# Attention output weights split ahead of the masks, two dead table buffers lent to the weight loads

## The chip, the cores and the metric

The kernel runs on all 8 cores of one Trainium2 chip. Each core computes 128 rows of the output and has five engines, each with its own list of instructions: TensorE (PE), VectorE (DVE), ScalarE (ACT), GpSimd (POOL) and SyncE (SP, which here only issues DMAs). The metric is the device time in microseconds of the slowest core. Lower is better.

## The reference, cut to what matters

One layer of a hybrid encoder on x [1, 1024, 1024], all in fp32:

```python
h = rmsnorm(x, norm_mix_pre)
proj = h @ w_in                                  # split: GLA heads, DSA heads, indexer
gla_out = gla_mixer(...)                         # gated linear attention, 4 heads
dsa_out = dsa_mixer(...)                         # top-256 keys per query by an indexer, softmax, 4 heads
mixed = concat([gla_out, dsa_out]) @ w_out       # [1024] x [1024, 1024]
x = x + rmsnorm(mixed, norm_mix_post)
hf = rmsnorm(x, norm_ffn_pre) @ w_ff1            # [1024, 4096]
x = x + rmsnorm(square(relu(hf)) @ w_ff2, norm_ffn_post)
```

## The kernel before

Each core owns 128 rows of the sequence (its queries) and computes keys, values and state for the 1024 rows it may look at. Every fp32 weight is multiplied in three passes: a weight `w` is split into a rounded high part `hi` (type fp32r) and a low part `lo = w - hi`, and the same is done for the activation, then `hi*hi + hi*lo + lo*hi` is accumulated in PSUM.

**Weight chunks.** Weights come in chunks of 128 x 2048 fp32 (1 MB). Each chunk goes through three steps. SP issues its DMA into a raw buffer (`load`). ACT writes the high part (`high`, line 801) into a slot of the split ring. DVE, or for some chunks POOL, writes the low part (`low`, line 1239 on DVE, line 1095 on POOL). The raw buffer is free again when the low part is written; a slot of the split ring is free when PE has used the chunk that was there. `CHUNKS` is the order of the chunks. `WO0` to `WO3` are the four chunks of `w_out`, used by `mix(0)` to `mix(3)` on PE. The 32 FFN chunks follow, `F1_ga`, `F1_gb`, `F2_ga`, `F2_gb` for the eight groups g, in the order F1_0, F1_1, F2_0, F1_2, F2_1, and so on; the trace prints their tensors as in_F_0a and so on, F1 and F2 alike. FFN chunks have six raw buffers, taken in turn as `FF_RAW_SLOTS` says, and six slots in the split ring (the last two, `more_hi` and `more_lo`, lie over the attention probabilities and need `pv_ready`).

**Order of the work.** There is no scheduler. Each engine has one hand-written list of instructions that runs in order, with waits on semaphores. SP's list is also in order, so a load whose buffer is not free holds up every load behind it.

**The stretch around the change**, in order of time. A search for the 256th best score occupies DVE until 131 us. Then PE makes the last projections and the transposed keys, ACT and DVE split them into `key_hi` and `key_lo`, and PE multiplies queries and keys head by head (`logits`). For each head DVE adds the mask and takes the maximum (`mask_logits`, line 1409), ACT takes the exponential, and DVE divides by the sum (`normalise`, line 1416, releasing `p_norm`). POOL meanwhile makes the low part of the values (`v_lo`, line 1203) and cuts the causal triangle (line 1206). When all four heads are normalised, PE turns the probabilities in eight tiles (`turn_probs`, line 663), ACT and DVE split each tile (`prob_hi`, `prob_lo`), PE makes the gated attention output (lines 675 and 679), ACT sums its squares (line 1003), POOL takes the inverse root (lines 1209, 1210), DVE scales it (`o_gla`, line 1441), PE turns it (line 691) and multiplies probabilities and values (`pv_ready` at the end). Then come `mix(0)` to `mix(3)`. When `mix(3)` is done, ACT squares the sum (line 1023), POOL takes the inverse root, DVE multiplies by the norm weight (line 1469) and makes the matrix `rstd_diag` (line 1472), PE makes the transposed residual (lines 709 and 713, 16 matmul passes each), and the FFN begins. ACT's list has the `high` of the first four FFN chunks ahead of the squares of line 1023, and DVE's list has the four `low` ahead of line 1469.

Of the kernel before, what the change touches and what calls it, by code (L numbers as in the profile page):

```python
# [27 lines left out]
P = 128  # L28
# [26 lines left out]
CHUNK_ELEMS = 2048  # L55
# [39 lines left out]
RAW_X, RAW_GATE = 6, 7  # L95
FF_RAW_SLOTS = (3, 0, 1, 4, 2, 5)
# [3 lines left out]
for _i, _n in enumerate(CHUNKS[FF_FIRST:]):  # L100
    RAW_SLOT[_n] = FF_RAW_SLOTS[_i % 6]
# [11 lines left out]
def width(n):  # L113
    return KT * U0_N if n == "U0" else D if n == "XN3" else CHUNK_ELEMS


def block_program(nc, t_in, out):
    base = ExitStack()
    with base:
# [3 lines left out]
        def region(name, words, *groups):  # L123

            made = []
            for group in groups:
                with ExitStack() as stack:
                    made += [sb_in(stack)(*g) for g in group]
            base.enter_context(nc.sbuf_tensor(name, [P, words], F32))
            return made  # L130
# [25 lines left out]
        (sq, gate, decay, raw_gate, own_t, _, at, x1t_hi, x1t_lo, ht_hi, ht_lo) = region(  # L156
# [4 lines left out]
            [("gap_at", [P, NB, 256]), ("at", [P, KT, 256])],  # L161
            [("x1t_hi", [P, KT, P], F32R), ("x1t_lo", [P, KT, P], F32R), ("ht_hi", [P, 2, 4, P], F32R),
# [75 lines left out]
            raw_in0 raw_in1 raw_in2 raw_in3 raw_in4 raw_in5 raw_in6 raw_in7 w_hi low_v low_g dq_half wo_used f1_half f2_half squared squared_act sums_used  # L238
# [14 lines left out]
        def raw_of(n):  # L253
            r = RAW_SLOT[n]
            return (raw[:, r] if r < RAW_SLOTS else (raw3, raw4, raw5, raw_x, raw_gate)[r - RAW_SLOTS][:])[:, 0:width(n)]
# [13 lines left out]
        def low_done(n):  # L269
            return q["low_v"] if LOW_ON[n] == "V" else q["low_g"], LOW_COUNT[n]  # L270
# [24 lines left out]
        def _(sp):  # L295
# [57 lines left out]
            for n in CHUNKS[FF_FIRST + 1:]:  # L353
                if RAW_BEFORE[n] is None:

                    sp.wait_ge(q["o_t_ready"] if RAW_SLOT[n] == 4 else q["out_ready"], 1)
                load(n)
# [423 lines left out]
        def _(act):  # L781
# [9 lines left out]
            def high(n):  # L791
                act.wait_ge(*raw_landed(n))
                if SLOT_BEFORE[n]:
                    act.wait_ge(*used(SLOT_BEFORE[n]))
                if n == "WO2":
                    act.wait_ge(q["gr_ready"], 1)
                if n == "WO3":
                    act.wait_ge(q["s_ready"], 1)
                if SLOT[n] >= 4 and INDEX[n] < FF_FIRST + 2:
                    act.wait_ge(q["pv_ready"], 1)  # L800
                act.copy(split_of(n)[0], raw_of(n)).then_inc(q["w_hi"], 1)  # L801
# [138 lines left out]
            for t in range(4):  # L940
                scaled(at[:, t, :], ps[:, 4 + t // 2, (t % 2) * 256:(t % 2 + 1) * 256],
                       w_pre[:, t:t + 1]).then_inc(q["at_top_done"], 1)
            for hh in range(2):
                act.wait_ge(q["key_t_ready"], hh + 1)
                act.copy(key_hi[:, hh * HALF:(hh + 1) * HALF], ps[:, hh, :]).then_inc(q["key_hi_done"], 1)
            high("WO0")
# [53 lines left out]
            high("WO1")  # L1000
# [5 lines left out]
            for kt in range(3, NB):  # L1006
                probs_high(kt)
                if kt == 3:
                    high("WO2")
                if kt == 5:  # L1010
                    act.wait_ge(q["o_t_ready"], 1)
                    act.copy(mix_hi[:, 0:4, :], ps[:, 1, :].rearrange("p (k n) -> p k n", k=4)).then_inc(q["mix_hi_done"], 1)
            high("WO3")
# [11 lines left out]
            high(CHUNKS[FF_FIRST + 4])  # L1025
            for k in range(KT):
                act.wait_ge(q["x1t_ready"], k // 2 + 1)
                scaled(x1t_hi[:, k, :], ps[:, X1_BANKS[k // 2], (k % 2) * P:(k % 2 + 1) * P],
                       w_fpre[:, k:k + 1]).then_inc(q["x1t_hi_done"], 1)
# [53 lines left out]
        def _(pool):  # L1083
# [102 lines left out]
            for i, x in enumerate((q_n, q_n, k_n, k_n)):  # L1186
# [20 lines left out]
                               pattern=[[0, 4], [1, P]], channel_multiplier=-1).then_inc(q["attn_masked"], 1)  # L1207
            pool.wait_ge(q["o_sq"], 1)
            link(pool.tensor_scalar(g_ms[:], g_ms[:], 1.0 / GLA_DV, EPS, ALU.mult, ALU.add))
            pool.tensor_tensor(g_ms[:], g_ms[:], half_neg[:, 0:4], ALU.pow).then_inc(q["o_rstd"], 1)  # L1210
            low("WO2")
# [15 lines left out]
        def _(dve):  # L1227
# [170 lines left out]
            link(dve.scalar_tensor_tensor(out=scores[:], in0=scores[:], scalar=-MASK, in1=ties[:], op0=ALU.mult, op1=ALU.add))  # L1398
            for hh in range(2):
                cols = slice(hh * HALF, (hh + 1) * HALF)  # L1400
                dve.wait_ge(q["key_hi_done"], hh + 1)
                dve.tensor_tensor(key_lo[:, cols], ps[:, hh, :], key_hi[:, cols].bitcast(F32), ALU.subtract).then_inc(q["key_lo_done"], 1)
# [14 lines left out]

            mask_logits(0)
# [7 lines left out]
            low("WO0")  # L1426
# [8 lines left out]
            low("WO1")  # L1435
# [20 lines left out]
            low("WO3")  # L1456
# [142 lines left out]
```

## Time and profile before

| | |
|---|---|
| median of 3 runs | 302.11 us (301.46 to 302.42) |
| the profiled execution, its own time | 300.68 us |
| its span on the slowest core (core 1), first to last instruction | 298.9 us |
| spans of the 8 cores | 295.7 to 298.9 us |
| PE busy | 263.6 us, 88% |
| DVE busy | 229.8 us, 77% |
| ACT busy | 177.1 us, 59% |
| POOL busy | 99.2 us, 33% |
| DMA | 61.54 MB, mean 206 GB/s |

The profiled execution lies 1.43 us below the median of the runs; 1.8 us of its own time lie outside the span. Busy shares are means over stages with different limits, so the rows below are read by stage.

### The profile page before, as it was taken

The numbers are of one execution on the slowest core, as the hardware profiler recorded it, in microseconds if no ns is written. First come the engines' busy times: TensorE is split into PE (matmuls) and PEld (weight loads), VectorE is DVE, ScalarE is ACT, GpSimd is POOL, SyncE is SP. The second block draws the span as 40 slices with busy tenths as digits, with TensorE's granted clock in tenths as the row PEclk, the third lists the DMA queues.
The fourth block names the chain that finished last, engine by engine and source line by source line (L and its number), as shares of the span: only waits on it lengthen the run. The fifth ranks groups of instructions, "written<-read, shape, count | busy, mean of one in ns | idle before, by whom it ended". The sixth has DMA issues, their size and how long they took to land.

```text
span 298.9 us, 3768 instructions; the slowest of 8 cores (295.7 to 298.9 us)
## 1 busy us (share of the span) xinstructions
PE 263.6 (88%) x1452; PEld 224.2 (75%) x1452; DVE 229.8 (77%) x301; ACT 177.1 (59%) x220; POOL 99.2 (33%) x77
## 2 busy tenths in 40 slices
PE   0395799999999899998998999379999999999991
PEld 0263799999999889973686878368888888888870
DVE  0599779478999999999469877585699797796742
ACT  3698506577655342112695982764988878777710
POOL 0000056144969997899045350015000000000001
PEclk9999579999999999999999999859999999999998
DMA  6999950021193246989200538999999999999201
GB/s 141 330 323 265 346 205 1 2 89 55 42 296 138 89 143 190 295 260 272 109 2 0 176 111 264 305 325 313 284 327 322 321 348 344 350 339 352 92 0 71
DMA packets 10218, 61.54 MB, mean 206 GB/s; under 512 B 1636, under 2 KB 2008, under 8 KB 3416
## 3 DMA queue, kind: packets, MB, share of 16 engines
q1 hardware_dynamic: 10200, 61.30, 63.6%
q8 instruction: 11, 0.18, 0.2%
q14 instruction: 7, 0.06, 0.1%
HBM read 60.77 MB, written 0.52 MB: 205 GB/s over the span
## 4 chain that ended last, share of the span: by engine, by line
PE 47%; DVE 33%; ACT 8%; DMA 6%; issue 3%; POOL 1%; SPq 0%; DVEq 0%; POOLq 0%; ACTq 0%
DVE junk L1374 14%; PE ps L368 13%; PE ps L369 12%; PE ps L370 12%; DMA raw<-in_F_1b 3%; DMA raw<-in_XT 3%; DVE xt_lo L1243 2%; PE ps L390 2%; DVE key L1382 2%; ACT ring_hi L801 2%; DVE reject L1375 2%; DVE prob L1416 2%; ACT xt_hi L804 1%; PE ps L713 1%; DVE scores L1362 1%
## 5 line engine op out<-in xcount | busy, mean ns | idle before, releaser
L1239 DVE TENSOR_TENSOR ring_lo<-raw,ring_hi 128x2048 fp32r<-128x2048 f32 (+1 forms) x27 | 60.2, 2245 | 18.6 <-ACT ring_hi L801 18.5
L801 ACT CAST ring_hi<-raw 128x2048 fp32r<-128x2048 f32 (+1 forms) x34 | 63.5, 1883 | 13.6 <-DMA raw<-in_U 4.4
L368 PE MATMUL ps<-ring_hi,xt_hi 128*128 128x256 f32 (+1 forms) x152 | 45.4, 299 | 1.4 <-POOL ring_lo L1095 1.4
L369 PE MATMUL ps<-ring_lo,xt_hi 128*128 128x256 f32 (+1 forms) x152 | 44.8, 295 | 0.0
L370 PE MATMUL ps<-ring_hi,xt_lo 128*128 128x256 f32 (+1 forms) x152 | 44.7, 294 | 0.0
L1374 DVE TENSOR_SCALAR_CACHE_REDUCE junk<-scores,key 128x1024 bf16<-128x1024 f32 x32 | 40.9, 1279 | 1.1
L1215 POOL TENSOR_SCALAR stat<-stat 128x1 f32<-128x1 f32 x3 | 3.3, 1111 | 111.0 <-ACT sq_junk L1078 86.9
L1095 POOL TENSOR_TENSOR ring_lo<-raw,ring_hi 128x2048 fp32r<-128x2048 f32 x7 | 32.7, 4682 | 0.5 <-ACT ring_hi L801 0.5
L1239 DVE TENSOR_TENSOR more_lo<-raw,more_hi 128x2048 fp32r<-128x2048 f32 x12 | 27.2, 2289 | 7.1 <-ACT more_hi L801 7.1
L368 PEld LDWEIGHTS ps<-ring_hi,xt_hi 128*128 128x128 f32 x152 | 30.1, 198 | 2.1 <-POOL ring_lo L1095 1.6
L369 PEld LDWEIGHTS ps<-ring_lo,xt_hi 128*128 128x128 f32 x152 | 30.1, 198 | 0.5
L370 PEld LDWEIGHTS ps<-ring_hi,xt_lo 128*128 128x128 f32 x152 | 30.1, 198 | 0.3
L801 ACT CAST more_hi<-raw 128x2048 fp32r<-128x2048 f32 x12 | 22.7, 1909 | 4.2 <-DMA raw<-in_F_0b 3.4
L419 PE MATMUL ps<-xt_hi,ring_hi 128*116 128x512 f32 x16 | 7.4, 461 | 12.4 <-ACT xt_hi L804 12.4
L368 PE MATMUL ps<-ring_hi,x1t_hi 128*128 128x512 f32 x40 | 16.1, 401 | 0.0
L368 PE MATMUL ps<-ak_hi,ring_hi 128*128 128x256 f32 x56 | 16.0, 285 | 0.0
L369 PE MATMUL ps<-ak_lo,ring_hi 128*128 128x256 f32 x56 | 15.8, 283 | 0.0
L370 PE MATMUL ps<-ak_hi,ring_lo 128*128 128x256 f32 x56 | 15.8, 283 | 0.0
L1116 POOL TENSOR_TENSOR rstd<-mean_sq,half_neg 128x8 f32<-128x8 f32 x1 | 3.7, 3686 | 36.4 <-DVE mean_sq L1276 36.4
L368 PE MATMUL ps<-ring_hi,ht_hi 128*128 128x512 f32 x40 | 15.7, 392 | 0.0
L370 PE MATMUL ps<-ring_hi,x1t_lo 128*128 128x512 f32 x40 | 15.6, 391 | 0.0
L369 PE MATMUL ps<-ring_lo,x1t_hi 128*128 128x512 f32 x40 | 15.6, 390 | 0.0
(268 smaller groups left out, 656.7 us busy)
## 6 DMA issues: line engine op xcount, KB each, us to landing
raw<-in_WO SPq DMA_DIRECT2D x4, 1024.0 KB, 5.9
raw<-in_XT SPq DMA_DIRECT2D x3, 1024.0 KB, 8.3
raw<-in_XN SPq DMA_DIRECT2D x3, 1024.0 KB, 5.9
raw<-in_DQ SPq DMA_DIRECT2D x2, 1024.0 KB, 5.4
w_gr<-in_GR SPq DMA_DIRECT2D x2, 1024.0 KB, 8.3
w_gv<-in_GV SPq DMA_DIRECT2D x2, 1024.0 KB, 8.3
raw<-in_F_0a SPq DMA_DIRECT2D x2, 1024.0 KB, 12.9
raw<-in_F_0b SPq DMA_DIRECT2D x2, 1024.0 KB, 7.9
```

The lines of the kernel that those rows point to most:

```text
L368: pe.matmul(out_ap, a_hi, b_hi, start=first, stop=False, skip_group_check=shared)
L369: pe.matmul(out_ap, a_hi, b_lo, start=False, stop=False, skip_group_check=shared)
L370: return pe.matmul(out_ap, a_lo, b_hi, start=False, stop=last, skip_group_check=shared)
L390: m = pe.matmul(ps[:, bank, :], own_t[:, k, :], w[:, i, :], start=(k == 0), stop=(k == KT - 1))
L419: pe.matmul(ps[0:U0_N, hh, :], u_hi[:, k, :], xt_hi[:, k, cols], start=(k == 0), stop=False)
L801: act.copy(split_of(n)[0], raw_of(n)).then_inc(q["w_hi"], 1)
L1095: pool.tensor_tensor(lo, raw_of(n), hi.bitcast(F32), ALU.subtract).then_inc(q["low_g"], 1)
L1239: dve.tensor_tensor(lo, raw_of(n), hi.bitcast(F32), ALU.subtract).then_inc(q["low_v"], 1)
L1243: return dve.scalar_tensor_tensor(out=dst, in0=src, scalar=scale, in1=hi.bitcast(F32), op0=ALU.mult, op1=ALU.subtract)
L1374: link(dve.tensor_scalar(junk[:], scores[:], thr, None, ALU.is_ge, ALU.add, accum_out=count[:]))
L1375: link(dve.tensor_scalar(reject[:], count[:], float(TOPK), bit, ALU.is_lt, ALU.mult))
L1382: lambda: dve.tensor_scalar(key[:], key[:], reject[:], following, ALU.bitwise_xor, ALU.bitwise_xor))
```

## The change

Five edits, all in the order of instructions and in buffers; no arithmetic changes.

1. ACT writes the high parts of `WO0`, `WO1` and `WO2` before `key_hi`, and that of `WO3` where that of `WO1` was.
2. DVE writes the low part of `WO0` before `key_lo`, that of `WO1` before the first mask, that of `WO3` where that of `WO1` was.
3. POOL writes the low part of `WO2` before it waits for the sum of squares (`o_sq`), where it stood behind that step.
4. Two new raw buffers, `raw_own` and `raw_at`, lie over tables that are dead by then (the transposed own rows, and `at`). They take `F1_1a` (once `gv_ready`) and `F1_1b` (once `s_ready`). The other FFN chunks take the old six buffers in another turn, so that eight FFN chunks can be loaded where six could.
5. ACT waits for the low parts of `F1_1a` and `F1_1b` before it writes `x1t_hi` and the first `ht_hi`, which lie over the two lent buffers.

```diff
-FF_RAW_SLOTS = (3, 0, 1, 4, 2, 5)
+RAW_X, RAW_GATE, RAW_OWN, RAW_AT = 6, 7, 8, 9
+FF_RAW_SLOTS = (0, 1, 4, 3, 2, 5)
...
-    RAW_SLOT[_n] = FF_RAW_SLOTS[_i % 6]
+    RAW_SLOT[_n] = (3, 2, RAW_OWN, RAW_AT)[_i] if _i < 4 else FF_RAW_SLOTS[(_i - 4) % 6]
...
             [("gap_at", [P, NB, 256]), ("at", [P, KT, 256])],
+            [("raw_own", [P, CHUNK_ELEMS]), ("raw_at", [P, CHUNK_ELEMS])],
...
-                    sp.wait_ge(q["o_t_ready"] if RAW_SLOT[n] == 4 else q["out_ready"], 1)
+                    sp.wait_ge(q[{4: "o_t_ready", 5: "out_ready", RAW_OWN: "gv_ready", RAW_AT: "s_ready"}[RAW_SLOT[n]]], 1)
                 load(n)
...
@@ ACT
+            for n in ("WO0", "WO1", "WO2"):
+                high(n)
             for hh in range(2):
                 act.wait_ge(q["key_t_ready"], hh + 1)
                 act.copy(key_hi[:, hh * HALF:(hh + 1) * HALF], ps[:, hh, :]).then_inc(q["key_hi_done"], 1)
-            high("WO0")
...
                 probs_high(kt)
-            high("WO1")
+            high("WO3")
             act.wait_ge(q["o_ready"], 1)
...
-                if kt == 3:
-                    high("WO2")
...
-            high("WO3")
             act.wait_ge(q["pv_ready"], 1)
...
             high(CHUNKS[FF_FIRST + 4])
+            act.wait_ge(*low_done(CHUNKS[FF_FIRST + 2]))
...
+                if g == 0:
+                    act.wait_ge(*low_done(CHUNKS[FF_FIRST + 3]))
...
@@ POOL
                                pattern=[[0, 4], [1, P]], channel_multiplier=-1).then_inc(q["attn_masked"], 1)
+            low("WO2")
             pool.wait_ge(q["o_sq"], 1)
...
-            low("WO2")
...
@@ DVE
             link(dve.scalar_tensor_tensor(out=scores[:], in0=scores[:], scalar=-MASK, in1=ties[:], op0=ALU.mult, op1=ALU.add))
+            low("WO0")
...
+            low("WO1")
             mask_logits(0)
...
             normalise(3)
-            low("WO0")
...
                 probs_low(kt)
-            low("WO1")
+            low("WO3")
             probs_low(3)
...
             mix_low(1, 6)
-            low("WO3")
```

On POOL, before, from the sum for the values' low part to the last low part that POOL makes (`ring_lo<-raw,ring_hi` is `WO2`):

```order
L1203 TENSOR_TENSOR v_lo<-kv_n,v_hi 128x1024 [waits masked,v_hi_done]
L1206 AFFINE_SELECT attn_m<-attn_m 128x512 [waits attn_evac]
L1209 TENSOR_SCALAR g_ms<-g_ms 128x4 [waits o_sq]
L1210 TENSOR_TENSOR g_ms<-g_ms,half_neg 128x4 [waits g_chain]
L1095 TENSOR_TENSOR ring_lo<-raw,ring_hi 128x2048 [waits w_hi]
```

The same place on POOL in the change:

```order
L1205 TENSOR_TENSOR v_lo<-kv_n,v_hi 128x1024 [waits masked,v_hi_done]
L1208 AFFINE_SELECT attn_m<-attn_m 128x512 [waits attn_evac]
L1097 TENSOR_TENSOR ring_lo<-raw,ring_hi 128x2048 [waits w_hi]
L1212 TENSOR_SCALAR g_ms<-g_ms 128x4 [waits o_sq]
L1213 TENSOR_TENSOR g_ms<-g_ms,half_neg 128x4 [waits g_chain]
```

The low part of `WO2` now stands directly behind the causal cut and no longer waits for ACT's sum of squares.

On SP, before, the loads from the first FFN chunk on (in_F_0a is `F1_0a`, the second one `F2_0a`):

```order
L306 DMA raw<-in_F_0a 128x2048
L306 DMA raw<-in_WO 128x2048 [waits low_v]
L352 DMA w_fpost<-in_w_fpost 128x1024 [waits key_roped]
L306 DMA raw<-in_F_0b 128x2048 [waits low_g]
L306 DMA raw<-in_F_1a 128x2048 [waits low_v]
L306 DMA raw<-in_F_1b 128x2048 [waits o_t_ready]
L306 DMA raw<-in_F_0a 128x2048 [waits low_v]
L306 DMA raw<-in_F_0b 128x2048 [waits out_ready]
```

And in the change:

```order
L307 DMA raw<-in_F_0a 128x2048
L307 DMA raw<-in_WO 128x2048 [waits low_v]
L353 DMA w_fpost<-in_w_fpost 128x1024 [waits key_roped]
L307 DMA raw<-in_F_0b 128x2048 [waits low_v]
L307 DMA raw_own<-in_F_1a 128x2048 [waits gv_ready]
L307 DMA raw_at<-in_F_1b 128x2048 [waits s_ready]
L307 DMA raw<-in_F_0a 128x2048 [waits low_g]
L307 DMA raw<-in_F_0b 128x2048 [waits low_v]
L307 DMA raw<-in_F_2a 128x2048 [waits o_t_ready]
```

`F1_0b` now waits for the low part of `WO1` (DVE) instead of that of `WO2` (POOL), `F1_1a` for the values' projection (`gv_ready`) instead of the low part of `WO3`, and `F1_1b` for the attention state (`s_ready`) instead of the turned output (`o_t_ready`).

On DVE, before, between the first rows that end the top-256 choice and the first mask (line 1409):

```order
L1398 SCALAR_TENSOR_TENSOR scores<-scores,ties 128x1024
L1402 TENSOR_TENSOR key_lo<-ps,key_hi 128x512 [waits key_hi_done,v_chain]
L1402 TENSOR_TENSOR key_lo<-ps,key_hi 128x512 [waits key_hi_done]
L1403 TENSOR_TENSOR scores<-scores,cap_sb 128x1024
L1409 ISA prob,p_max<-ps,scores 128x1024 [waits logit_ready,mask_ready]
```

And in the change:

```order
L1400 SCALAR_TENSOR_TENSOR scores<-scores,ties 128x1024
L1241 TENSOR_TENSOR ring_lo<-raw,ring_hi 128x2048 [waits w_hi,v_chain]
L1405 TENSOR_TENSOR key_lo<-ps,key_hi 128x512 [waits key_hi_done] x2
L1406 TENSOR_TENSOR scores<-scores,cap_sb 128x1024
L1241 TENSOR_TENSOR ring_lo<-raw,ring_hi 128x2048 [waits w_hi,mask_ready]
L1412 ISA prob,p_max<-ps,scores 128x1024 [waits logit_ready]
```

Two low parts (`WO0`, `WO1`) have moved in, one ahead of `key_lo` and one ahead of the first mask.

## Rows read from the trace of the kernel before

**Rows 1.** Windows of core 1: length, busy time by engine, clock, DMA share, GB/s.

```profile
156.00:164.00 8.00, 6.53 (x32) 5.01 (x32) 7.83 (x13) 4.85 (x9) 4.71 (x3) 1.00 0.00 0
200.00:281.00 81.00, 81.00 (x368) 66.90 (x368) 65.67 (x38) 62.97 (x52) 4.39 (x2) 0.99 0.95 320
```

**Rows 2.** The chain that ended last, 178 to 200: start, length, what.

```profile
178.17 2.21 DVE ring_lo L1239
...
180.77 9.62 DMA raw<-in_F_1b
190.41 1.91 ACT ring_hi L801
...
194.55 1.29 DVE relu_h L1469 x2
...
196.21 3.78 PE ps L713 x16
```

**Rows 3.** Timeline of DVE, 144 to 164: start, length, what, idle before.

```profile
144.09 1.29 DVE L1402 TENSOR_TENSOR key_lo<-ps,key_hi 128x512 fp32r<-128x512 f32 x2 [1.93 <-ACT key_hi L945]
...
148.79 1.23 DVE L1409 CUSTOM_DVE_ANT_0 prob<-ps,scores 128x1024 f32<-128x1024 f32 x1 [2.28 <-PE ps L370]
...
158.73 2.95 DVE L1416 TENSOR_SCALAR prob<-prob,p_inv 128x1024 f32<-128x1024 f32 x1
...
161.78 0.94 DVE L1416 TENSOR_SCALAR prob<-prob,p_inv 128x1024 f32<-128x1024 f32 x1
...
162.83 0.75 DVE L1416 TENSOR_SCALAR prob<-prob,p_inv 128x1024 f32<-128x1024 f32 x1
```

**Rows 4.** Timeline of POOL, 158 to 176.

```profile
158.76 2.36 POOL L1203 TENSOR_TENSOR v_lo<-kv_n,v_hi 128x1024 fp32r<-128x1024 f32 x1 [1.47 <-DVE p_bias L1411]
161.08 1.10 POOL L1206 TENSOR_SCALAR_AFFINE_SELECT attn_m<-attn_m 128x512 f32<-128x512 f32 x1
...
171.21 4.60 POOL L1095 TENSOR_TENSOR ring_lo<-raw,ring_hi 128x2048 fp32r<-128x2048 f32 x1
```

**Rows 5.** Timeline of ACT, 143 and 177.

```profile
143.40 1.08 ACT L945 CAST key_hi<-ps 128x512 fp32r<-128x512 f32 x2 [6.84 <-PE ps L592]
...
177.34 1.92 ACT L801 CAST more_hi<-raw 128x2048 fp32r<-128x2048 f32 x1
```

**Rows 6.** Timeline of PE, 31 and 158 to 190.

```profile
31.66 1.78 PE L431 MATMUL ps<-tab,u_t 116*128 116x116 f32 x8 [1.74 <-ACT u_t L823]
...
158.54 3.72 PE L613 MATMUL ps<-w_gv,at 128*128 128x256 f32 x16
163.73 1.50 PE L663 MATMUL ps<-tab,prob 128*128 128x128 f32 x12 [1.47 <-DVE prob L1416]
...
166.77 0.48 PE L368 MATMUL ps<-prob_hi,v_hi 128*128 128x512 f32 x1
...
172.46 0.66 PE L691 MATMUL ps<-tab,o_gla 128*128 128x128 f32 x4 [0.31 <-DVE o_gla L1441]
...
187.57 1.95 PE L709 MATMUL ps<-tab,x_own 128*128 128x128 f32 x16
```

**Rows 7.** Windows of 2 us, columns as in rows 1 (clock third from last).

```profile
40.00:42.00 2.00, 2.00 (x14) 2.00 (x14) 1.02 (x4) 0.00 (x0) 1.55 (x4) 0.66 0.68 209
...
192.00:194.00 2.00, 0.00 (x0) 0.00 (x0) 1.66 (x1) 1.64 (x6) 0.42 (x1) 0.50 1.02 336
...
200.00:202.00 2.00, 2.00 (x6) 1.58 (x6) 1.75 (x5) 1.97 (x5) 0.23 (x1) 0.56 1.07 336
```

**Rows 8.** Timeline of SP: the loads of F1_0b and F1_3a.

```profile
175.84 0.33 SPq L306 DMA_DIRECT2D raw<-in_F_0b  x1
...
203.52 0.33 SPq L306 DMA_DIRECT2D raw<-in_F_3a  x1
```

**Rows 9.** Timelines of DVE and of POOL at 201 us.

```profile
201.21 4.60 DVE L1239 TENSOR_TENSOR ring_lo<-raw,ring_hi 128x2048 fp32r<-128x2048 f32 x2
...
201.77 1.80 POOL L1215 TENSOR_SCALAR stat<-stat 128x1 f32<-128x1 f32 x1 [6.30 <-ACT sq_junk L1032]
```

More of the change, by code:

```diff
@@ L93 @@
     LOW_ON[_n] = "V"
-RAW_X, RAW_GATE = 6, 7
-FF_RAW_SLOTS = (3, 0, 1, 4, 2, 5)
+RAW_X, RAW_GATE, RAW_OWN, RAW_AT = 6, 7, 8, 9
+FF_RAW_SLOTS = (0, 1, 4, 3, 2, 5)
 RAW_SLOT = {"XT3": RAW_X, "XN3": RAW_GATE}
@@ L154, in block_program @@
             [("gap3", [P, CHUNK_ELEMS]), ("raw4", [P, CHUNK_ELEMS]), ("raw5", [P, CHUNK_ELEMS])])
-        (sq, gate, decay, raw_gate, own_t, _, at, x1t_hi, x1t_lo, ht_hi, ht_lo) = region(
+        (sq, gate, decay, raw_gate, own_t, _, at, raw_own, raw_at, x1t_hi, x1t_lo, ht_hi, ht_lo) = region(
             "gate_hold", 4 * S,
@@ L237, in block_program @@
         q = {n: base.enter_context(nc.semaphore(n)) for n in """
-            raw_in0 raw_in1 raw_in2 raw_in3 raw_in4 raw_in5 raw_in6 raw_in7 w_hi low_v low_g dq_half wo_used f1_half f2_half squared squared_act sums_used
+            raw_in0 raw_in1 raw_in2 raw_in3 raw_in4 raw_in5 raw_in6 raw_in7 raw_in8 raw_in9 w_hi low_v low_g dq_half wo_used f1_half f2_half squared squared_act sums_used
             tab_in pre_in rope_in small_in cap_in late_in fpost_in own_t_in whole_in0 whole_in1 whole_in2 whole_in3 own_t_done
@@ L254, in raw_of @@
             r = RAW_SLOT[n]
-            return (raw[:, r] if r < RAW_SLOTS else (raw3, raw4, raw5, raw_x, raw_gate)[r - RAW_SLOTS][:])[:, 0:width(n)]
+            return (raw[:, r] if r < RAW_SLOTS else (raw3, raw4, raw5, raw_x, raw_gate, raw_own, raw_at)[r - RAW_SLOTS][:])[:, 0:width(n)]
         def split_of(n):
```

## The prediction

> **What bounds the kernel now.** I read the table of windows first. In the FFN stretch, from 200 to 281 us, PE is busy all 81 us of 81 at a clock of 0.99 [rows 1]: that stretch is bound by PE, and a change ahead of it moves the end by as much as it moves the FFN's start, as long as weights keep coming. DMA is 0.95 busy there, so supply has to be looked at. Ahead of it lies a stretch with no DMA at all (156 to 164 us, 0 GB/s) [rows 1].
>
> Then I read the chain of waits between 178 and 200 us [rows 2]. The low part of WO3 ends at 180.4, which frees the raw buffer for F1_1a; F1_1b is issued right behind and takes 9.62 us to land. ACT writes its high part at 190.41 and only then can take the squares that the norm needs. DVE's product with the norm weight starts at 194.55 and PE's 16 passes (line 713) at 196.21. But the sum they wait for was complete at 187.57, where PE went on to line 709 [rows 6]. So some 6.7 us of PE's idleness come from FFN weights landing late: F1_0b was issued at 175.84 only [rows 8], with DMA idle since before 156.
>
> Last, the timelines of the single engines at the places that the edits touch [rows 3, 4, 5, 6].
>
> **The change part by part.**
>
> *High and low parts of WO0 to WO2 ahead of the masks: cost 0, up to 0.2.* ACT stands idle 6.84 us before key_hi at 143.40 [rows 5]. Three high parts of 1.92 us make 5.8 us, so they fit, with 1.1 us to spare. If their data or slots were late, each us beyond that would delay key_hi. DVE stands idle 1.93 us before key_lo and 2.28 us before the first mask [rows 3]. A low part takes 2.2 to 2.3 us (4.60 for two) [rows 9]. The first ends some 0.3 us after key_lo could have begun, but key_lo then ends before 145.9 and PE uses it only after its projection (logits end 148.7, when the mask starts). The second ends about when the mask could have begun. What is left over, 0.2 us, is behind the exponential of head 0 on ACT, so I take 0; without that cover it would be 0.2 + 0.2.
>
> *Low part of WO2 on POOL, now at 162.2 instead of 171.21: cost 4.3.* This is the part of the change that I hold to be dear. The division of head 1 on DVE took 2.95 us at 158.73, that of head 3 took 0.75 at 162.83 [rows 3], the same instruction on the same shape. During the long one, POOL ran v_lo from 158.76 to 161.12 [rows 4], and DVE was done 0.56 us after that. The division of head 2 took 0.94 and ended 0.54 us after POOL's causal cut. So a division begins its work only when POOL's instruction is over. In the other direction it is the same: POOL's small instruction at 201.77 took 1.80 us, ending when the first of DVE's two low parts was through (201.21 plus half of 4.60) [rows 9]. It got in between the two, so the one that waits is served next.
>
> Now in the change: POOL asks for WO2's low part at 162.18. The division of head 2 has waited since 161.78, so it goes first, until 162.72. POOL goes next, 4.60 us [rows 4], until 167.3. The division of head 3 comes at 162.83 and has to wait for that: it ends at 167.3 + 0.56 = 167.86 instead of 163.58. That is 4.3 us, and p_norm, all of PE's turning, the attention output and the mix wait for it. From both sides: 0 if DVE and POOL can share here, 4.6 if POOL goes before the division of head 2.
>
> The Trainium skill ("SBUF — State Buffer", section "Who interferes with whom") states that DVE and GpSimd share one pair of ports under an exclusive lock, that tensor_scalar can enter a mode that needs the pair, and that whoever issues first holds it for the whole instruction. By that rule this edit costs what the rows give, 4.3 us, and the whole change 3.2 us of gain; if the two engines shared bandwidth instead, the edit would cost under 1 us. The trace agrees with the lock: 2.95 us against 0.75.
>
> *The clock after the longer gap: cost 1.7.* PE's last matmuls ahead of the turning end at 162.26, and it resumes at 163.73 [rows 6]; the change makes the gap 162.26 to 168.0, 5.7 us. After the gap of 6.69 us before line 713 the granted clock was 0.50 and came back within 200 to 202 (0.56 there, so at 201.76), 5.6 us after PE resumed at 196.21 [rows 2, 7]. I expect the same fall to the 1.2 GHz level here. 5.6 us at half speed are 2.8 us of lost PE work. PE is idle 0.31 us before 172.46 [rows 6], which takes up part of it: 2.5. ACT and DVE set the pace of some of PE's steps between 166.77 and 172.46, so I take 1.7. From both sides: 0 if the clock does not fall, 2.8 if nothing hides any of it. PE's stretch from 163.73 to 166.77, 3.04 us of 128-column passes, would double.
>
> *FFN loads earlier: gain 9.2.* F1_0b goes out when the low part of WO1 is done (about 149), F1_1a then too, F1_1b at about 162, all in a stretch without DMA. So the four high parts on ACT follow one another from 177.34 on [rows 5] (times without the delay above), the last done at 184.7, and the four low parts on DVE begin at 179.26 (177.34 + 1.92), since WO3's low part no longer stands ahead of them. They end 4 x 2.2 later, at 188.1. ACT takes the squares once the sum is complete at 187.6. DVE's product (1.29) ends at 189.4, rstd_diag 0.3 later, and line 713 starts at 189.75 instead of 196.21: 6.46 us. PE then has almost no gap behind line 709 (187.57 + 1.95 = 189.5), so the clock stays at 2.4 GHz. Line 713's 16 passes take 1.95 us like line 709's instead of 3.78: 1.83. The FFN's matmuls from 199.99 to 201.76, at half speed before, gain 1.77 / 2 = 0.88. Sum: 6.46 + 1.83 + 0.88 = 9.2. If line 713 met another gap as long, 2.7 of it would be gone.
>
> *Supply in the FFN: 0.* F1_3a, the eleventh chunk, waits for the low part of F2_0a, which DVE writes behind x1t_lo in both kernels, so it is issued some 2 us before the 203.52 of now [rows 8]. Chunks behind it are issued as PE frees the ring, at the same distance from PE as before, with ten chunks ahead of them already landed. The two new waits on ACT are for low parts that DVE has made before the norm's product: 0.
>
> **Sum:** 9.2 - 4.3 - 1.7 = 3.2 us of gain. Profiled execution: 300.7 - 3.2 = 297.5, span 295.7. The median of the runs lies 1.4 above the profiled execution; against it, 302.1 - 3.2 = 298.9 us.
>
> **The rivals.**
>
> *A, the forecast:* lock and clock, 298.9. With the clock's cost between 0.8 and 2.8 it is 298.0 to 300.0. Chance 0.50.
>
> *B, the clock does not fall.* The gap of 5.7 us is shorter than the 6.69 that is seen to bring it down; against it, a gap of 1.47 us is the only one nearby seen to leave it at 1.00, far from 5.7. Gain 9.2 - 4.3 = 4.9: 297.2. Chance 0.17.
>
> *C, POOL's low part is hidden.* The division of head 3 gets in before POOL, or the wait is shorter. The only thing for it: rows 3 show no division against an instruction as long as 4.60. Then neither the 4.3 nor the clock costs anything: 302.1 - 9.2 = 292.9. Chance 0.12.
>
> *D, the FFN becomes bound by DMA.* It is at 0.95 over 81 us [rows 1]. Then the end moves only as far as the issue of F1_3a, 1.9 us: 300.2. Against it: PE is never idle there now, with fewer chunks landed at its start. Chance 0.06.
>
> *E, slower: the clock stays down.* Place: PE's work from 168.0 on. Half speed costs half of its length less the 0.3 us of idleness, so the gain of 4.9 is used up once it lasts 10.4 us, until 178.4. The longest return in this trace came at 41.3 us (0.66 in 40 to 42) [rows 7], some 9.7 us after PE had resumed at 31.66 with short passes [rows 6]; the same length here would leave 0.4 us of gain, 301.7. If it lasted through the mix, 20 us, 9.7 us would be lost and the time would be 306.9. Chance of over 10.4 us: 0.10.
>
> The remaining 0.05 is spread around no change.
>
> *The change doesn't do what it says:* if the loads did not go out early, the lock would still cost and the kernel would be near 307; SP's order shows no wait that would hold them, so this is within E's chance.
>
> **How the numbers follow.** The predicted time is A's. The range of 80% reaches to C on the low side (292.7) and to the upper end of A and D with a margin for the spread of the runs (301.4). A's own range is 298.0 to 300.0. A measurement of this kernel tells about 0.3% (0.9 us) from no change. Faster by more than that: A, B, C, D and nearly nothing of the rest: 0.82. Within 0.3%: 0.07 (part of E's approach and the remainder). Slower: 0.11.
>
> **What the profile of the changed kernel would show.** The divisions at 158.7 and 161.8 as now, and that of head 3 some 5 us long, ending 0.56 us after POOL's low part (C: 0.75). PE's turning at 168.0, with a clock of 0.50 around 165 to 173 (B: 1.00). Three high parts on ACT directly ahead of key_hi, which still starts at 143.4. F1_0b issued at about 149. The four high parts of the FFN's first chunks without idle time between them, and no idle PE time over 0.5 us ahead of line 713, which takes 2 us. The FFN as gapless as now; a wait of PE for a low part in it would be D. The forecast is wrong if the division of head 3 is not held up, if key_hi or the first mask starts late, or if ACT still waits for F1_1b.

## The result and the profile after

| | before | changed |
|---|---|---|
| median | 302.11 us (3 runs) | 298.52 us (4 runs) |
| lowest | 301.46 us | 297.76 us |
| the profiled execution, its own time | 300.68 us | 298.47 us |
| its span on the slowest core | 298.9 us (core 1) | 296.6 us (core 3) |
| spans of the 8 cores | 295.7 to 298.9 us | 294.1 to 296.6 us |

The changed kernel is faster by 3.6 us in the medians; its ratio to the kernel before is 0.988, interval 0.9851 to 0.991, which is 2.7 to 4.5 us. The profiled executions differ by less, 2.2 us. The forecast was 298.9 us.

In part of the executions some or all cores ran at a lower mean clock (mostly 0.88 to 0.91 instead of 0.96 to 0.98) and the execution took 10 us longer or more; their times and cores are left out, so some kernels have only one or two times, and e6, e7 and e8, which ran in no other way, are set against executions of the kernel before at that same clock.

All that follows is core 3 of the changed kernel, its slowest; lines of the code stand one to three further down than before (line 713 is now L714, and the division L1416 is L1419). DVE's timeline first, to be held against [rows 3]: start, length, line, what, idle time before.

```profile
142.67 2.29 DVE L1241 TENSOR_TENSOR ring_lo<-raw,ring_hi 128x2048 fp32r<-128x2048 f32 x1
144.88 1.28 DVE L1405 TENSOR_TENSOR key_lo<-ps,key_hi 128x512 fp32r<-128x512 f32 x2
...
147.32 2.29 DVE L1241 TENSOR_TENSOR ring_lo<-raw,ring_hi 128x2048 fp32r<-128x2048 f32 x1
149.53 1.22 DVE L1412 CUSTOM_DVE_ANT_0 prob<-ps,scores 128x1024 f32<-128x1024 f32 x1
...
162.56 0.94 DVE L1419 TENSOR_SCALAR prob<-prob,p_inv 128x1024 f32<-128x1024 f32 x1
...
163.61 4.79 DVE L1419 TENSOR_SCALAR prob<-prob,p_inv 128x1024 f32<-128x1024 f32 x1
```

The first two low parts fill DVE's idle time; `key_lo` and the first mask stand directly behind them. The division of head 1 (2.95 us) and that of head 2 are as they were; the last one takes 4.79 us where it took 0.75. POOL shows why, against [rows 4]:

```profile
159.54 2.36 POOL L1205 TENSOR_TENSOR v_lo<-kv_n,v_hi 128x1024 fp32r<-128x1024 f32 x1 [1.49 <-DVE p_bias L1414]
161.86 1.10 POOL L1208 TENSOR_SCALAR_AFFINE_SELECT attn_m<-attn_m 128x512 f32<-128x512 f32 x1
162.94 4.92 POOL L1097 TENSOR_TENSOR ring_lo<-raw,ring_hi 128x2048 fp32r<-128x2048 f32 x1
```

POOL's low part ends at 167.86, and the division at 168.40, 0.54 us later. PE comes next, against [rows 6]:

```profile
168.55 2.79 PE L664 MATMUL ps<-tab,prob 128*128 128x128 f32 x12 [5.52 <-DVE prob L1419]
171.14 1.92 PE L676 MATMUL ps<-v_own,attn_m 128*128 128x128 f32 x8
172.85 1.80 PE L680 MATMUL ps<-s_in,qfull_bd 128*128 128x128 f32 x8
...
194.06 1.95 PE L710 MATMUL ps<-tab,x_own 128*128 128x128 f32 x16
196.47 2.05 PE L714 MATMUL ps<-rstd_diag,relu_h 128*128 128x128 f32 x16 [0.47 <-DVE rstd_diag L1474]
```

PE idles 5.52 us, and its first 12 passes then take 2.79 us instead of 1.50. At the other end, L714 waits 0.47 us and takes 2.05 us where line 713 took 3.78. The windows give the clock (third from last), with DMA share and GB/s behind it:

```profile
166.00:168.00 2.00, 0.00 (x0) 0.00 (x0) 2.00 (x1) 0.00 (x0) 1.85 (x1) 0.89 0.62 258
168.00:170.00 2.00, 1.45 (x7) 1.48 (x8) 0.41 (x1) 0.32 (x1) 0.00 (x0) 0.50 0.44 106
...
174.00:176.00 2.00, 2.00 (x13) 1.77 (x13) 2.00 (x1) 1.32 (x9) 0.09 (x1) 0.90 0.00 0
...
196.00:198.00 2.00, 1.53 (x14) 1.54 (x14) 1.67 (x4) 1.46 (x4) 0.02 (x1) 1.00 0.88 295
...
200.00:281.00 81.00, 81.00 (x373) 66.97 (x373) 65.46 (x35) 63.96 (x52) 4.38 (x2) 1.00 0.85 286
```

The clock goes to the 1.2 GHz level while PE idles and is back at about 174.4 (0.90 in 174 to 176), 5.8 us after PE resumed. Cores 4 and 6 do the same (5.8 and 5.7 us). On the other five cores the gap of PE is as long, but the clock is back 2.9 to 3.3 us after PE resumed. Core 0, for one, resumes at 167.24 and has its clock back at about 170.2:

```profile
168.00:170.00 2.00, 2.00 (x11) 2.00 (x10) 0.86 (x2) 1.17 (x2) 0.00 (x0) 0.50 0.90 311
170.00:172.00 2.00, 2.00 (x18) 1.96 (x17) 1.22 (x2) 1.93 (x2) 0.00 (x0) 0.96 0.37 147
```

Back on core 3, the clock stays at 1.00 around L714. The FFN has no idle time on PE, and DMA is 0.85 busy in it where it was 0.95 [rows 1]. SP's list, against [rows 8], shows three loads of the FFN ahead of 164 us:

```profile
149.64 0.33 SPq L307 DMA_DIRECT2D raw<-in_F_0b  x1
150.01 0.43 SPq L307 DMA_DIRECT2D raw_own<-in_F_1a  x1
163.06 0.33 SPq L307 DMA_DIRECT2D raw_at<-in_F_1b  x1
...
202.32 0.33 SPq L307 DMA_DIRECT2D raw<-in_F_3a  x1
```

ACT no longer waits for `F1_1b` (against the chain of [rows 2]); its four high parts run on, and only then it waits 1.79 us for PE's sum:

```profile
183.83 3.71 ACT L802 CAST more_hi<-raw 128x2048 fp32r<-128x2048 f32 x2
...
189.25 1.91 ACT L802 CAST ring_hi<-raw_at 128x2048 fp32r<-128x2048 f32 x1
192.95 0.60 ACT L1022 ACTIVATE sq_junk<-ps 128x512 bf16<-128x512 f32 x1 [1.79 <-PE ps L371]
```

### The profile page after: what moved, and what is told of

Read it like the earlier page. It is cut to its first block, busy times and chain, and to the rows that moved or that the text cites. A ratio compares the mean times of both kernels' runs of the same rounds, so it can differ in the third digit from the quotient of the medians.

```text
span 296.6 us, 3770 instructions; the slowest of 8 cores (294.1 to 296.6 us)
## 1 busy us (share of the span) xinstructions
PE 263.6 (89%) x1452; PEld 224.5 (76%) x1452; DVE 233.8 (79%) x301; ACT 177.3 (60%) x220; POOL 96.1 (32%) x77
## 4 chain that ended last, share of the span: by engine, by line
PE 52%; DVE 31%; DMA 6%; ACT 5%; issue 2%; SPq 1%; POOL 0%; DVEq 0%; POOLq 0%; ACTq 0%
PE ps L369 14%; DVE junk L1376 14%; PE ps L371 14%; PE ps L370 14%; DMA raw_x<-in_XT 4%; DVE prob L1419 3%; PE ps L391 2%; DVE key L1384 2%; DMA raw<-in_U 2%; DVE reject L1377 2%; PE ps L664 2%; PE ps L466 1%; DVE scores L1364 1%; PE ps L614 1%; DVE ring_lo L1241 1%
## 5 line engine op out<-in xcount | busy, mean ns | idle before, releaser
L1241 DVE TENSOR_TENSOR ring_lo<-raw,ring_hi 128x2048 fp32r<-128x2048 f32 (+1 forms) x25 | 55.7, 2243 | 16.7 <-ACT ring_hi L802 16.6
L802 ACT CAST ring_hi<-raw 128x2048 fp32r<-128x2048 f32 (+1 forms) x32 | 59.5, 1880 | 14.2 <-DMA raw<-in_U 4.9
L369 PE MATMUL ps<-ring_hi,xt_hi 128*128 128x256 f32 (+1 forms) x152 | 45.3, 298 | 1.4 <-POOL ring_lo L1097 1.4
L1376 DVE TENSOR_SCALAR_CACHE_REDUCE junk<-scores,key 128x1024 bf16<-128x1024 f32 x32 | 40.9, 1279 | 1.1
L1217 POOL TENSOR_SCALAR stat<-stat 128x1 f32<-128x1 f32 x3 | 2.4, 804 | 108.3 <-ACT sq_junk L1080 85.9
L371 PE MATMUL ps<-ring_hi,ht_lo 128*128 128x512 f32 x40 | 15.6, 390 | 0.0
```

The source lines that it names most:

```text
L369: pe.matmul(out_ap, a_hi, b_hi, start=first, stop=False, skip_group_check=shared)
L371: return pe.matmul(out_ap, a_lo, b_hi, start=False, stop=last, skip_group_check=shared)
L1241: dve.tensor_tensor(lo, raw_of(n), hi.bitcast(F32), ALU.subtract).then_inc(q["low_v"], 1)
L1376: link(dve.tensor_scalar(junk[:], scores[:], thr, None, ALU.is_ge, ALU.add, accum_out=count[:]))
```

## The experiments

When a core reaches its first mask differs by up to 4 us among cores and executions of one kernel. So the table counts from the start of the first mask on each core: to the first turned tile, to the passes of line 713 (rstd_diag), and to the end of the core's span.

In the kernels with the early low parts the first mask itself starts about 5.7 us after `key_hi` on some cores and 5.4 us after it on the others (in the changed kernel on five and three of the eight); in the kernels without them it is 5.4 everywhere. The first kind turns 0.3 us sooner after the mask, so that `key_hi` to turn is 24.4 us on all cores of the changed kernel, against 20.3 before. That is why the table has two values for the turn there, and it is taken into account below where it matters.

| kernel | cores | mask to turn | mask to line 713 | mask to end, mean (range) |
|---|---|---|---|---|
| before | 8 | 14.9 | 45.2 to 47.8 | 148.5 (146.9 to 150.1) |
| changed | 8 | 18.7 to 19.0 | 46.1 to 46.9 | 146.6 (146.1 to 147.1) |
| e1, low part of WO2 put back | 4 | 14.6 to 15.0 | 40.9 to 41.2 | 141.4 (141.1 to 141.7) |
| e2, PE kept at work | 8 | 18.6 to 19.0 | 44.9 to 45.3 | 145.6 (145.1 to 146.5) |
| e3, half of it put back | 4 | 16.5 to 16.6 | 42.8 to 44.5 | 143.8 (142.9 to 144.8) |
| e4, lent buffers alone | 6 | 14.9 | 42.0 to 42.2 | 142.0 (141.9 to 142.4) |
| e5, orders alone | 8 | 18.7 to 19.0 | 46.1 to 46.7 | 148.9 (147.0 to 150.5) |
| e11, buffers, v_lo late | 8 | 13.3 | 40.4 | 140.5 (140.2 to 140.9) |
| e9, e1 and v_lo late | 8 | 13.0 to 13.3 | 39.3 to 39.6 | 139.7 (139.3 to 140.4) |
| e10, e9 and WO3 late | 8 | 13.0 to 13.3 | 39.2 to 39.5 | 139.4 (139.1 to 139.6) |

**e1_pool_back**: the changed kernel with one line put back to where it stood.

```diff
                                pattern=[[0, 4], [1, P]], channel_multiplier=-1).then_inc(q["attn_masked"], 1)
-            low("WO2")
             pool.wait_ge(q["o_sq"], 1)
...
             pool.tensor_tensor(g_ms[:], g_ms[:], half_neg[:, 0:4], ALU.pow).then_inc(q["o_rstd"], 1)
+            low("WO2")
```

> The changed kernel with one edit undone: the low part of WO2 on GpSimd stands behind the inverse root again. Lock theory (the division of head 3 waits for GpSimd's low part, and the clock falls in the longer gap): the division takes 0.75 us instead of 4.79, PE turns the probabilities 4 to 5 us earlier at a clock of 1.00, and the time is 9.2 us under the kernel before, about 293.0 (ratio 0.970), 5.5 under the changed kernel. Rival (the late turning comes from something else in the new order, the early high and low parts for instance): 298 to 299, as the changed kernel.

Measured: 294.52 us in one execution, with 302.08 and 303.2 of the kernel before on that chip. DVE on core 4, the last division:

```profile
163.82 0.75 DVE L1419 TENSOR_SCALAR prob<-prob,p_inv 128x1024 f32<-128x1024 f32 x1
```

The turn comes 4.1 us sooner after the mask than in the changed kernel, line 713 5.4 sooner, and the end 5.2. So this one edit costs 5.2 us. The rest of the change is worth 148.5 - 141.4 = 7.1 us in the mean of the cores, and 8.0 on the four that were slowest before.

**e2_pe_fill**: the changed kernel, with 48 transposes of the identity into an unused stretch of PSUM while PE waits for the last division.

```diff
             pe.wait_ge(q["masked"], 4)
+            for i in range(48):
+                pe.transpose(ps[:, 2, (i % 4) * P:(i % 4 + 1) * P], ident, ident)
             pe.wait_ge(q["p_norm"], 4)
```

> The changed kernel with 48 transposes of the identity on PE ahead of its wait for the last division, some 5 us of work into a PSUM bank that is free then. The division is held up as in the changed kernel. Clock theory: the clock stays at 1.00 from 164 to 176, the twelve turnings take 1.5 us instead of 2.79, and the time is 1.7 to 1.9 us under the changed kernel, about 296.7. Rival (half speed is hidden by ACT and DVE): 298.5, within 0.3 of the changed kernel.

Measured: 299.12 us in one execution, and the time missed what was expected. PE and the window of core 3:

```profile
164.08 5.40 PE L670 MATMUL ps<-tab 128*128 128x128 f32 x48
169.72 1.53 PE L664 MATMUL ps<-tab,prob 128*128 128x128 f32 x12 [0.24 <-DVE prob L1421]
```

```profile
170.00:172.00 2.00, 2.00 (x21) 2.00 (x20) 0.96 (x2) 1.58 (x4) 0.00 (x0) 1.00 0.49 115
```

The clock stays at 1.00 and the 12 passes take 1.53 us; the division is as long as before (4.86). Line 713 comes 1.2 us sooner after the mask (45.2 against 46.4), the end 1.0. Counted from `key_hi`, line 713 comes 1.2 us sooner than on the five cores where the clock was soon back, and 1.6 to 1.7 than on the three where it was not. That is the price of the clock. It does not appear in the one time, because the cores reached the first mask 1.4 us later in that execution than in that of the changed kernel (149.9 against 148.5 in the mean), ahead of the added passes; why was not settled, and e1, from the same chip, was late too (149.8 on its four cores).

**e3_half_low**: the low part of WO2 cut in two halves, 1024 columns each, the second behind the inverse root.

```diff
-            low("WO2")
+            pool.wait_ge(q["w_hi"], INDEX["WO2"] + 1)
+            hi, lo = split_of("WO2")
+            pool.tensor_tensor(lo[:, 0:1024], raw_of("WO2")[:, 0:1024], hi.bitcast(F32)[:, 0:1024], ALU.subtract)
             pool.wait_ge(q["o_sq"], 1)
...
+            pool.tensor_tensor(lo[:, 1024:2048], raw_of("WO2")[:, 1024:2048], hi.bitcast(F32)[:, 1024:2048],
+                               ALU.subtract).then_inc(q["low_g"], 1)
```

> The changed kernel with the low part of WO2 cut in two: the first 1024 columns where the change puts it, the other 1024 behind the inverse root. Lock theory: GpSimd holds the ports 2.36 us instead of 4.6, the division of head 3 takes 2.6 us (not 4.79), PE's gap is 3.3 us. If the clock stays up in that gap the time is 295.0 to 295.5, if it falls about 296.7. Rival (a fixed cost of any GpSimd work there, not its length): the division stays near 4.8 us and the time near 298.5.

Measured: 296.92 us in one execution. POOL and DVE on core 3:

```profile
163.55 2.76 POOL L1212 TENSOR_TENSOR ring_lo<-raw,ring_hi 128x1024 fp32r<-128x1024 f32 x1
```

```profile
164.22 2.64 DVE L1423 TENSOR_SCALAR prob<-prob,p_inv 128x1024 f32<-128x1024 f32 x1
```

The division is held until 166.86, 0.55 us behind POOL's end at 166.31, and takes 0.75, 2.64 or 4.79 us as POOL's instruction is moved away (e1), is half as long, or is whole. In the last two the end of POOL's instruction sets it, which a mere sharing of bandwidth would not give. This is the rule of the Trainium skill ("SBUF — State Buffer", section "Who interferes with whom") that the one who comes second waits for the whole instruction; the trace agrees.

**e4_buffers_only**: the kernel before with edits 4 and 5 alone (the lent buffers and their two waits, as in the diff of the change).

> The kernel before with the two lent buffers and the new turn of the raw buffers alone; the high and low parts of WO0 to WO3 stay where they were. My theory: F1_0b goes out at 170, F1_1a and F1_1b right behind it, all land before ACT needs them; the low part of WO3 still stands ahead of the four FFN low parts on DVE (2.2 us, of which 1 shows), line 713's counterpart starts near 190.7 at full clock: a gain of 8.2 us, about 294.0 (ratio 0.973), without the lock's cost. Rival (the loads need the early splits to go out): 299 to 302.

Measured: 294.37 and 294.5 us, ratio 0.9729, interval 0.9651 to 0.9807. Without the orders of the change the loads find their way early enough: `F1_1b` is issued on core 3 at 171.24.

ACT still waits for both, 1.01 and 0.39 us, but its squares wait for PE's sum and no more for a load:

```profile
182.37 1.91 ACT L802 CAST ring_hi<-raw_own 128x2048 fp32r<-128x2048 f32 x1 [1.01 <-DMA raw_own<-in_F_1a]
184.68 1.92 ACT L802 CAST ring_hi<-raw_at 128x2048 fp32r<-128x2048 f32 x1 [0.39 <-DMA raw_at<-in_F_1b]
186.75 0.60 ACT L1024 ACTIVATE sq_junk<-ps 128x512 bf16<-128x512 f32 x1 [0.16 <-PE ps L371]
```

So nearly the whole gain lies in the buffers, and this kernel beats the changed one by some 4 us.

**e5_order_only**: the kernel before with edits 1 to 3 alone.

> The kernel before with the moved high and low parts alone; the raw buffers stay the six of before. My theory: the early low parts free the old buffers early enough (F1_1a goes out at about 176, F1_1b at about 180, and lands before ACT needs it at 189), so the buffers add nothing to the orders: 298.5, within 0.3 of the changed kernel. Rival (the lent buffers carry the gain): F1_1b lands late and the time is 300 or more.

Measured: 302.4 us in one execution, so the expected gain is not there. `F1_1b` goes out at 179.65 and is in time, as expected, and the time is that of the rival all the same: the shortage comes behind it. Up to line 713 all goes as in the changed kernel (46.1 to 46.7 us after the mask, division 4.79). Behind it the cores take 100.9 to 104.0 us, the changed kernel 100.0 to 100.6. SP and the windows on core 0, the slowest:

```profile
194.27 0.33 SPq L306 DMA_DIRECT2D raw<-in_F_0b  x1
194.65 0.44 SPq L306 DMA_DIRECT2D raw<-in_F_2a  x1
```

```profile
190.00:196.00 6.00, 6.00 (x35) 5.13 (x33) 5.89 (x5) 3.60 (x6) 0.85 (x2) 1.00 0.00 0
...
240.00:260.00 20.00, 18.33 (x81) 14.51 (x81) 15.74 (x9) 15.03 (x11) 0.00 (x0) 1.00 1.00 344
260.00:280.00 20.00, 18.84 (x87) 15.25 (x86) 14.71 (x8) 15.17 (x13) 0.00 (x0) 1.00 0.98 351
```

`F2_0b` (the second in_F_0b) waits for `out_ready`, the end of `mix(3)`. Behind it in SP's list stand F1_2a, F1_2b and F2_1a, whose buffers are free with the low parts of the first three FFN chunks. By the chain below these end at about 188, 190.3 and 192.5 (4.49 us for two from 185.79, 4.42 for two from 190.29), yet the loads go out at 194.65 and later: no DMA moves from 190 to 196. The same wait was there before, but on its core 1 `out_ready` came 8.45 us ahead of line 713 (187.76 and 196.21), and here 2.2 us (194.27 and 196.50). DMA has some 6 us less to run ahead of the FFN, works at 0.98 to 1.00 in it, and PE idles 2.8 of 40 us. The chain shows a load at every step of the FFN:

```profile
185.79 4.49 DVE more_lo L1237 x2
190.29 4.42 DVE ring_lo L1237 x2
...
197.57 18.04 DMA raw<-in_F_1b
...
262.88 14.70 DMA raw<-in_F_6b
```

This is what rival D of the prediction feared, in a kernel without the lent buffers. The orders alone, then, give nothing: what they win ahead of line 713 is lost in the lock and in the FFN's supply.

**e6_vlo_late**: the kernel before, with POOL's `v_lo` behind the causal cut and behind the last division.

```diff
-            pool.wait_ge(q["v_hi_done"], 1)
-            pool.wait_ge(q["masked"], 4)
-            pool.tensor_tensor(v_lo[:], kv_n[:, :, P:256], v_hi[:].bitcast(F32), ALU.subtract).then_inc(q["v_lo_done"], 1)
-
             pool.wait_ge(q["attn_evac"], 1)
...
+            pool.wait_ge(q["v_hi_done"], 1)
+            pool.wait_ge(q["masked"], 4)
+            pool.wait_ge(q["p_norm"], 4)
+            pool.tensor_tensor(v_lo[:], kv_n[:, :, P:256], v_hi[:].bitcast(F32), ALU.subtract).then_inc(q["v_lo_done"], 1)
```

> The kernel before with one edit: GpSimd makes the values' low part after the last division (it waits for p_norm 4) and behind the causal cut. Lock theory: the division of head 1 takes 0.75 us instead of 2.95, the last division ends near 161.5 instead of 163.58, and PE turns at about 162.3, when its own matmuls are done: 1.3 to 1.5 us earlier. But ahead of the FFN ACT still waits for F1_1b, whose load waits for the low part of WO3, which comes as much earlier: 300.8 (ratio 0.995). Rival (the long division is DVE's own, or PE waits for the values' low part then): 302.2 or more.

Measured: 312.3 to 313.3 us, against 314.4 and 315.4 of the kernel before with all its cores at that clock, so its time decides little. The stretch up to the turn had a clock of 1.00. DVE and POOL on core 1:

```profile
159.06 0.75 DVE L1416 TENSOR_SCALAR prob<-prob,p_inv 128x1024 f32<-128x1024 f32 x1
...
161.45 2.73 DVE L1239 TENSOR_TENSOR ring_lo<-raw,ring_hi 128x2048 fp32r<-128x2048 f32 x1
```

```profile
162.01 4.39 POOL L1207 TENSOR_TENSOR v_lo<-kv_n,v_hi 128x1024 fp32r<-128x1024 f32 x1
```

The divisions of 2.95 and 0.94 us [rows 3] become 0.75 each, and the turn starts 13.3 us after the mask instead of 14.9. So the lock already cost the kernel before 1.6 us. Now it is `v_lo` that waits: 4.39 us instead of 2.36 [rows 4], ending at 166.40, 2.2 us behind DVE's low part. PE idles 0.82 us until 166.50, where its first product of probabilities and values starts. That this is made up again is shown by e11 below, which has the same wait (0.83 us) and where the 1.6 us reach the end.

**e7_best1, e8_best2**: e1 with `v_lo` late as in e6; and that with the high and low part of WO3 later as well (ACT behind the squares of `o_sq`, DVE behind the last `prob_lo`). The edit of e8 beyond e7:

```diff
@@ ACT
-            high("WO3")
             act.wait_ge(q["o_ready"], 1)
...
             m.then_inc(q["o_sq"], 1)
+            high("WO3")
...
@@ DVE
-            low("WO3")
             probs_low(3)
...
             probs_low(7)
+            low("WO3")
             mix_low(1, 6)
```

> The changed kernel with WO2's low part on GpSimd behind the inverse root and the values' low part behind the last division: no GpSimd instruction that reads SBUF beside a division but the causal cut. Lock theory: 9.2 + 1.4 = 10.6 us under the kernel before, 291.6 (ratio 0.965). Rival (something else bounds by then): 293, as the kernel with the first edit alone.

> As the kernel with both GpSimd edits, and WO3's high part on ACT behind the sum of squares instead of ahead of it, its low part on DVE ahead of the mix's second low part. The sum of squares comes 0.9 us earlier, and GpSimd's inverse root no longer waits for DVE's low part (1.25 us to 0.23): 1.5 to 1.9 us less, 289.9. Rival (PE is the bound by then, or the waiting turned tiles on ACT are): 291 to 291.6.

Measured: 306.64 and 306.38 us beside the 314.4 and 315.4 of the kernel before. The turn comes 13.0 us after the mask in both (13.3 on one core of e7 and two of e8). Whether they differ stays open in these runs.

**e9_best1_again, e10_best2_again, e11_buffers_vlo**: the same two on another chip, and e4 with `v_lo` late (no edit of the orders 1 to 3).

> The changed kernel with both GpSimd edits (WO2's low part behind the inverse root, the values' low part behind the last division), on a chip that is hopefully undisturbed. Its first runs were all at a mean clock of 0.90, as those of the kernel before beside it. There PE turned the probabilities 13.0 us after the first mask, against 14.9 before. Expected now: from the first mask to line 713's counterpart 39.5 us, to the end 140.0, time 292.5 to 293 (ratio 0.969). Rival (what comes earlier is lost again ahead of the mix): 294.4, as with the first GpSimd edit alone.

> The same with WO3's high part behind the sum of squares. In the first profiles the stretch from the first mask to line 713's counterpart was 40.2 us against 40.0 to 40.4 without it, so this edit looks worth nothing: 292.5 to 293, within 0.3 of the kernel without it. Rival (the disturbed clock hid it): 1 us less.

> The kernel before with the two lent buffers and the values' low part behind the last division; none of the WO edits. The buffers alone made it 294.4, and PE turned 14.9 us after the first mask; with the values' low part moved 13.3. Expected: 1.3 us less than the buffers alone, 293.1 (ratio 0.970). Rival (the division that is no longer held up only lengthens the wait for WO1's high part): 294.4.

Measured: e9 292.26 us (one execution); e10 290.81 and 292.11, ratio 0.9666, interval 0.956 to 0.9772; e11 292.7, 291.8 and 293.35, ratio 0.9703, interval 0.9581 to 0.9826; the kernel before 301.9 and 301.14 on that chip. From mask to end, late `v_lo` is worth 1.6 us (e11 against e4: 140.5 and 142.0) and 1.7 (e9 against e1). The orders of edits 1 and 2, with the lock out of the way, are worth 0.8 (e9 against e11), or 0.6 counted from `key_hi`. Moving WO3 once more is worth 0.3 (e10 against e9). Where the gain of the orders comes from can be read at the end of the mix. PE reaches line 709 42.5 to 42.6 us after `key_hi` in both kernels. DVE of core 2 in e11, with the low part of WO3 first, then the four of the FFN, then the product with the norm weight:

```profile
176.57 2.28 DVE L1243 TENSOR_TENSOR ring_lo<-raw,ring_hi 128x2048 fp32r<-128x2048 f32 x1
...
187.58 1.28 DVE L1473 TENSOR_TENSOR relu_h<-ps,w_post 128x512 f32<-128x512 f32 x2
```

And of core 2 in e9, where only the four of the FFN are left:

```profile
177.71 4.50 DVE L1241 TENSOR_TENSOR more_lo<-raw,more_hi 128x2048 fp32r<-128x2048 f32 x2 [1.12 <-ACT more_hi L802]
...
186.52 1.28 DVE L1471 TENSOR_TENSOR relu_h<-ps,w_post 128x512 f32<-128x512 f32 x2
```

So one low part, that of WO3, stands in the way of the product in e11. Of its 2.2 us, 1.1 would have been a wait for ACT anyway. PE idles 1.24 us ahead of line 713 in e11 and 0.47 in e9, and that 0.8 us is the whole difference there.

On PE the turn follows its own matmuls with no idle time in e9 (core 3):

```profile
159.62 3.40 PE L614 MATMUL ps<-w_gv,at 128*128 128x256 f32 x15
162.86 1.47 PE L664 MATMUL ps<-tab,prob 128*128 128x128 f32 x12
```

The best version found, e10, takes 290.8 to 292.1 us, 10 us less than the kernel before and some 7 less than the changed one.

## Why the prediction was right, and where it was off

The mechanism was that of the forecast (case A), and the median lies 0.4 us from it. That the two are so close is luck: the profiled execution was forecast at 297.5 us and took 298.47, a gain of 2.2 us and not 3.2, and the forecast then added 1.4 us for the median, which in the changed kernel lies only 0.05 us above the profiled execution. The two misses nearly cancel. The terms, on the cores that set the time:

- **Lock, 4.3 us.** Right, and 4.1 when measured. The division took 4.79 us and ended 0.54 us behind POOL; undoing the one line brings the turn 4.1 us forward (e1). Halving POOL's instruction takes 2.15 us off the division (e3). Rival C is out: all eight cores show the long division.
- **Clock, 1.7 us.** The fall came on all eight cores, the length of 5.6 us only on three of them (5.7 to 5.8); on the other five the clock was back after 2.9 to 3.3. So the price was right for three cores (1.6 to 1.7 up to line 713, e2) and too high for five (1.2); in the mean it was 1.0 to 1.2 by e2, and 1.3 up to line 713 by e1 (5.4 less 4.1). The prediction took its length from one return, that of core 1 around line 713. Rivals B and E are out; against B the kernel before had more than core 1 showed, since on its cores 4 and 7 gaps of 4.45 and 4.41 us ahead of line 713 were followed by the fall.
- **Loads earlier, 9.2 us.** The mechanism held: line 713 starts 6.5 us sooner after the mask than on the four slow cores of before (47.5 in the mean, 41.0 on the four cores of e1), forecast 6.46. The mis-sized terms are the 1.83 + 0.88 for the clock behind it. They were read on core 1, where the clock came back 5.6 us after line 713 had started; on cores 5 and 6 it came back after 2.9. From line 713 to the end the four slow cores took 101.9 us in the mean before, and the four cores of e1 100.4: 1.5, not 2.7. So the load term was 8.0 on the slow cores, with what the moved low part of WO3 adds (next point).
- **Early high and low parts, 0 to 0.2.** Right, and by the cover that was named. The first mask did start 0.3 us late on five of the eight cores (5.68 us after `key_hi` instead of 5.39), which the prediction gave as a sign of being wrong, but none of it reached the turn (24.4 us after `key_hi` on all eight). Beside that the orders gain 0.4 to 0.6 us to the end, counted from `key_hi` (e1 against e4, e9 against e11), 0.8 at line 713: with the low part of WO3 out of the way the four low parts of the FFN are done sooner. The prediction had this inside its load term, where it let these four begin at 179.26.
- **Supply, 0.** Right for the changed kernel: no idle time in the FFN, `F1_3a` out at 202.32. But the reason given, that each chunk behind is issued at the same distance from PE, was too short. e5 has the same FFN and starves. In the changed kernel `out_ready` holds up the tenth chunk and not the sixth; that this is what keeps it fed is read from the two lists of loads, no run moved this wait alone.

Sum with measured sizes: 8.0 - 5.2 = 2.8 us on the slow cores (4.1 and 1.1 are the lock's and the clock's), against 3.2. The other four cores gained less than a third of that (147.5 to 146.7 from mask to end, where the slow ones went from 149.4 to 146.5): before, their lines 713 came at 45.2 to 46.0 us, since their last load landed sooner, 7.3 to 8.2 us after its issue where the slow cores had 9.6 to 10.0. On core 3 of the kernel before the chain has

```profile
180.69 8.22 DMA raw<-in_F_1b
```

where core 1 had 9.62 [rows 2]. The change takes that load off the chain, and the eight cores draw together: 1.0 us from the shortest to the longest stretch, where it was 3.2. The measured gain holds also the start of the first mask, which lay 0.6 us earlier in the changed kernel's profiled execution (148.48 against 149.05 in the mean); no experiment ties that to the change.

My expectations for e1, e2, e5 and e10 missed their times. e1's carried the oversized clock term, and its execution reached the first mask late; e5's took the supply for granted; e10's was 0.4 to 2 us too high.

## What to carry to other kernels

When work is moved into an engine's idle time, ask what the other engine does in that very microsecond: here an instruction of POOL, idle otherwise, held up a short one of DVE on the critical path and cost more than the whole net gain. Look for the same collision in the kernel as it is, since the cure (starting POOL's work after the last division) brought the turn forward 1.6 us there too, and was worth 1.6 us at the end on top of the lent buffers. And a list of loads that runs in order is judged by its latest wait: lending a dead buffer to the loads took that wait out of the way and carried nearly all of the gain, while starting the consumer earlier without it only moved the shortage into the next stage.

## What the runs showed of the hardware

- **The clock after a short gap falls on some cores only.** In e3 PE idled 3.35 us on each of the four cores counted. The 12 passes behind it, on cores 2, 4 and 3:

```profile
166.00 1.50 PE L664 MATMUL ps<-tab,prob 128*128 128x128 f32 x12 [3.36 <-DVE prob L1423]
```

```profile
165.04 1.77 PE L664 MATMUL ps<-tab,prob 128*128 128x128 f32 x12 [3.36 <-DVE prob L1423]
```

```profile
167.01 2.79 PE L664 MATMUL ps<-tab,prob 128*128 128x128 f32 x12 [3.35 <-DVE prob L1423]
```

  One kernel, one gap, three outcomes: no fall, a fall only late in the passes, and the full one. From mask to line 713 the cores took 42.8, 43.3 and 44.0 us. A gap of 1.47 us never brought it down (before, e1, e4) and one of 5.5 us did on all eight cores (changed, e5). How soon it was back differed as well: in the changed kernel 2.9 to 3.3 us after PE resumed on five cores and 5.7 to 5.8 on three.
- **The wait works both ways.** DVE's low part reads two tensors and holds off POOL as POOL's holds off DVE: `v_lo` took 4.39 us in e6 behind DVE's low part and 2.36 otherwise.
- **The time from issue to landing of one load depends on the core** (7.3 to 10.0 us for `F1_1b` in the kernel before, each behind the loads of the chunks ahead of it), and so does what a late load costs.
